# Semaphore clears behind the weight refills, and a blockwise triangular inversion done in column halves, in a four-layer mixed sequence model

**Trace summary.** How to read it: one execution, slowest core, us unless ns; L and a number is a source line. 1 busy time by engine, 2 the same in 40 slices (tenths; PEclk the granted TensorE clock), 3 DMA queues, 4 the chain that set the end, 5 groups by cost and what they waited for, 6 DMA issues and landing times.

```text
span 3403.9 us, 41428 instructions
## 1 busy us (share of the span) xinstructions
PE 3184.4 (94%) x16984; PEld 2479.2 (73%) x16984; DVE 1865.2 (55%) x2766; ACT 1158.7 (34%) x1785; POOL 157.1 (5%) x129
## 2 busy tenths in 40 slices
PE   9968888999899978999989999999999889999999
PEld 6647756888677756888667578788887657878887
DVE  4673455333567755334376754664647665466463
ACT  4331224232333333323254232432334333243232
POOL 0122200000000001000100000100000000010000
PEclk9989999999999989999999999999999999999999
DMA  4110012222211112222311122223222112222322
GB/s 171 62 50 3 18 50 69 93 99 87 82 62 62 62 38 74 99 87 99 120 50 62 50 75 94 92 90 102 86 95 91 62 48 87 92 95 86 106 82 80
DMA packets 41560, 264.84 MB, mean 78 GB/s; under 512 B 4600, under 2 KB 4984, under 8 KB 13980
## 3 DMA queue, kind: packets, MB, share of 16 engines
q1 hardware_dynamic: 41364, 262.18, 22.6%
q10 hardware_dynamic: 8, 0.01, 0.0%
HBM read 260.07 MB, written 3.42 MB: 77 GB/s over the span
## 4 chain that ended last, share of the span: by engine, by line
PE 73%; DVE 8%; ACT 3%; issue 2%; DVEq 0%; ACTq 0%
PE psum L338 22%; PE psum L339 22%; PE psum L340 22%; DVE w_lo L320 1%; PE psum L910 1%; PE psum L919 1%; ACT tiles L940 1%; PE psum L763 1%; PE psum L1838 1%; PE psum L1839 1%; PE psum L1840 1%; DVE tiles L965 1%; DVE tiles L1642 1%; ACT xT L794 1%; PE psum L1750 1%
## 5 line engine op out<-in xcount | busy, mean ns | idle before, releaser
L338 PE MATMUL psum<-hi,w_hi 128*128 128x512 f32 x3672 | 1476.1, 402 | 49.1 <-DVE lo L775 27.1
L339 PE MATMUL psum<-lo,w_hi 128*128 128x512 f32 x3672 | 1456.5, 397 | 0.0
L340 PE MATMUL psum<-hi,w_lo 128*128 128x512 f32 x3672 | 1455.5, 396 | 0.0
L338 PEld LDWEIGHTS psum<-hi,w_hi 128*128 128x128 f32 x3672 | 692.9, 189 | 232.1 <-issue 43.0
L320 DVE TENSOR_TENSOR w_lo<-ring,w_hi 128x1024 fp32r<-128x1024 f32 (+1 forms) x495 | 604.2, 1221 | 430.4 <-ACT w_hi L312 429.7
L312 ACT ACTIVATE w_hi<-ring 128x1024 fp32r<-128x1024 f32 (+1 forms) x495 | 505.2, 1021 | 946.2 <-PE psum L340 884.5
L339 PEld LDWEIGHTS psum<-lo,w_hi 128*128 128x128 f32 x3672 | 693.2, 189 | 169.4 <-issue 5.6
L340 PEld LDWEIGHTS psum<-hi,w_lo 128*128 128x128 f32 x3672 | 692.2, 189 | 169.6
L728 DVE SCALAR_TENSOR_TENSOR xT<-xT,psum 128x512 f32<-128x512 f32 x96 | 66.0, 687 | 239.6 <-PE psum L340 239.6
L940 ACT ACTIVATE tiles<-tiles,small 128x256 f32<-128x256 f32 (+3 forms) x176 | 95.0, 541 | 166.0 <-DVE small L965 165.4
L1518 DVE TENSOR_TENSOR tiles<-tiles 128x512 f32<-128x512 f32 x64 | 44.3, 693 | 180.7 <-ACT tiles L1510 180.7
(11 more groups left out here) (238 smaller groups left out, 2518.8 us busy)
## 6 DMA issues: line engine op xcount, KB each, us to landing
ring<-in_weights SPq DMA_DIRECT2D x211, 1024.0 KB, 4.8
ring<-in_weights SPq DMA_DIRECT2D x28, 704.0 KB, 4.0
ring<-in_weights SPq DMA_DIRECT2D x4, 896.0 KB, 4.5
ring<-in_weights SPq DMA_DIRECT2D x3, 832.0 KB, 4.4
xT<-in_x SPq DMA_DIRECT2D x8, 256.0 KB, 5.9
tiles<-bias_repeated SPq DMA_DIRECT2D x8, 256.0 KB, 7.2
out<-xT SPq DMA_DIRECT2D x8, 256.0 KB, 2.8
held<-in_const SPq DMA_DIRECT2D x1, 1344.0 KB, 7.7
```

What stands on the lines that cost most here:

```text
L338: pe.matmul(out, hi, rhs.hi(first + at), start=(at == 0), stop=False)
L339: pe.matmul(out, hi, rhs.lo(first + at), start=False, stop=False)
L340: last = pe.matmul(out, lo, rhs.hi(first + at), start=False, stop=(at == total - 1))
```

**Old kernel.**

| what | us |
|---|---|
| median of 3 runs (3405.16 to 3405.72) | 3405.43 |
| the profiled execution: its own time | 3405.72 |
| its span, from the first to the last instruction | 3403.9 |
| busy: PE (94%), PE's weight loads (73%) | 3184.4, 2479.2 |
| busy: DVE (55%), ACT (34%), POOL (5%) | 1865.2, 1158.7, 157.1 |
| granted clock of PE, mean | 0.977 |

**Task.**

```python
x = first_block(...)      # layer 0: RWKV-7 time mix and MoBA attention side by side, then an MLP
                          # layer 1: attention in three dilations, then an MLP; layer norms after each
return second_block(...)  # 2 layers: differential attention, retention and a short convolution,
                          # gated and summed, then a gated FFN with a convolution
```

```python
def step(S, inp):
    r_t, w_t, k_t, v_t, a_t, b_t = inp
    sa = jnp.einsum('bhvk,bhk->bhv', S, a_t)
    S = S * w_t[:, :, None, :] + sa[..., None] * b_t[:, :, None, :] + v_t[..., None] * k_t[:, :, None, :]
    return S, jnp.einsum('bhvk,bhk->bhv', S, r_t)
```

**Modification.** In `emit`, SP's order in a stage becomes: refills up to `lead_end` only (not `lead_end + AHEAD`), the stage's loads, refills up to `end + AHEAD`, then the clear, then the stores. In `invert`, a level's 8 chunks are done as two halves of 4, each with its own PSUM banks and its own counts.

```diff
                 if st.lead_end is not None:
-                    k.fill(sp, st.lead_end + AHEAD)
+                    k.fill(sp, st.lead_end)
                 if st.loads is not None:
                     st.loads(sp)
-                st.clear(k, sp)
                 if st.end is not None:
                     k.fill(sp, st.end + AHEAD)
+                st.clear(k, sp)
...
+        part = [slice(0, T // 2), slice(T // 2, T)]
+        own = [range(0, NCHUNK // 2), range(NCHUNK // 2, NCHUNK)]
...
-            if l >= 2:
-                pe.wait_ge(x_ready, t)
-            small_products(pe, bank(l, "p"), level, X).then_inc(p_done, 1)
-            pe.wait_ge(p_copied, l)
-            if l < LEVELS - 1:
-                small_products(pe, bank(l, 0), XT, PR).then_inc(xp_done, 1)
-            small_products(pe, bank(l, 1), PR, XT).then_inc(xp_done, 1)
+            for g in range(2):
+                if l >= 2:
+                    pe.wait_ge(x_ready, n - 2 + g + 1)
+                small_products(pe, bank(l, g, "p"), level, X, own[g]).then_inc(p_done, 1)
+            for g in range(2):
+                pe.wait_ge(p_copied, n + 2)
+                if l < LEVELS - 1:
+                    small_products(pe, bank(l, g, 0), XT, PR, own[g])
+                small_products(pe, bank(l, g, 1), PR, XT, own[g]).then_inc(xp_done, 1)
...
+                act.activation(PR[:, part[g]], bank(l, g, "p")[:, part[g]], ACT.Copy).then_inc(p_copied, 1)
...
+                if l < LEVELS - 1:
+                    dve.tensor_tensor(X[:, w], X[:, w], bank(l, g, 0)[:, w], ALU.add)
+                dve.tensor_tensor(XT[:, w], XT[:, w], bank(l, g, 1)[:, w], ALU.add).then_inc(x_ready, 1)
```

More of the change, by code:

```diff
@@ L1298, in invert, with bank @@
         X, XT, NT, PR, level = self.X, self.XT, self.NT, self.AK, self.level
+        part = [slice(0, T // 2), slice(T // 2, T)]
+        own = [range(0, NCHUNK // 2), range(NCHUNK // 2, NCHUNK)]
         self.i = dict(p_done=p_done, p_copied=p_copied, xp_done=xp_done, x_ready=x_ready)
-        def bank(l, what):
+        def bank(l, g, what):
             p, q = (0, 2) if l % 2 else (2, 0)
-            return self.banks[p] if what == "p" else self.banks[q + what]
+            return self.banks[p + g] if what == "p" else self.banks[(q if g == 0 else p) + what]
         def gpsimd(pool, t):
@@ L1309, in gpsimd @@
             if l >= 2:
-                pool.wait_ge(p_done, l - 1)
+                pool.wait_ge(p_done, 2 * (l - 1))
             pool.tensor_tensor(blocks(level), blocks(NT), spread(k.c(f"up{l}")), ALU.mult).then_inc(level_ready, 1)
         def tensor(pe, t):
-            l = t + 1
+            l, n = t + 1, 2 * t
             if t == 0 and same_stage:
@@ L1319, in tensor @@
             pe.wait_ge(level_ready, l)
-            if l >= 2:
-                pe.wait_ge(x_ready, t)
-            small_products(pe, bank(l, "p"), level, X).then_inc(p_done, 1)
-            pe.wait_ge(p_copied, l)
-            if l < LEVELS - 1:
-                small_products(pe, bank(l, 0), XT, PR).then_inc(xp_done, 1)
-            small_products(pe, bank(l, 1), PR, XT).then_inc(xp_done, 1)
+            for g in range(2):
[7 more added lines that the diff above has]
+                small_products(pe, bank(l, g, 1), PR, XT, own[g]).then_inc(xp_done, 1)
         def scalar(act, t):
             l = t + 1
[L1330 to L1333, removed]
+            for g in range(2):
+                act.wait_ge(p_done, 2 * t + g + 1)
+                if l >= 2:
+                    act.wait_ge(xp_done, 2 * (t - 1) + g + 1)
+                act.activation(PR[:, part[g]], bank(l, g, "p")[:, part[g]], ACT.Copy).then_inc(p_copied, 1)
         def vector(dve, t):
             l = t + 1
[L1337 to L1341, removed]
+            for g in range(2):
+                w = part[g]
+                dve.wait_ge(xp_done, 2 * t + g + 1)
+                if l < LEVELS - 1:
+                    dve.tensor_tensor(X[:, w], X[:, w], bank(l, g, 0)[:, w], ALU.add)
+                dve.tensor_tensor(XT[:, w], XT[:, w], bank(l, g, 1)[:, w], ALU.add).then_inc(x_ready, 1)
         return Work(LEVELS - 1, tensor, scalar, vector, gpsimd)
@@ L1352, in tensor @@
             if t == 0:
-                pe.wait_ge(self.i["x_ready"], LEVELS - 1)
-                pe.wait_ge(self.i["p_copied"], LEVELS - 1)
+                pe.wait_ge(self.i["x_ready"], 2 * (LEVELS - 1))
+                pe.wait_ge(self.i["p_copied"], 2 * (LEVELS - 1))
                 small_products(pe, b4[0], self.tokA, self.XT).then_inc(ta_done, 1)
@@ L1384, in gpsimd @@
             if n == 0:
-                pool.wait_ge(self.i["xp_done"], 2 * LEVELS - 3)
+                pool.wait_ge(self.i["xp_done"], 2 * (LEVELS - 1))
                 pool.memset(S(0), 0.0).then_inc(cleared, 1)
```

**Outcome.** Run time went up by 1.6%.

| | us |
|---|---|
| before, median of 4 runs (3405.16 to 3406.32) | 3405.57 |
| changed, median of 4 runs (3458.49 to 3463.58) | 3461.68 |
| ratio, with its 95% interval | 1.0164 [1.0146, 1.0181] |
| the profiled execution of the changed kernel, its own time and span | 3461.23, 3459.4 |
| its granted clock of PE, mean (before 0.977) | 0.967 |

The changed kernel is 56 us slower. The forecast was 3450.7: the direction is right, the time lies inside the range for 8 in 10 (3441 to 3462) by a hair, and outside the likeliest case's own range (3444 to 3458). The 3462 was the sum of the last rival, whose late refill didn't happen, so it is partly luck that the range holds the time. Between the two profiled executions lie 55.5 us, and those are accounted for here.

A forecast was written before the change was run, and what follows sets the result against it. PE's weight-product matmuls were taken to bound the kernel. 3405.7 + 37.6 (seam waits) + 12.0 (low clock) - 4.3 (inversion) = 3451.0, put at 3450.7 us for the median; range for 8 in 10: 3441 to 3462.

The forecast's parts named there:

- likeliest case: Whole kernel: seam waits and low clock outweigh the inversion's gain, 3450.7 us, own range 3444 to 3458; chance 75%.
- the last rival: Every seam: low clock 2.9 us instead of 2.0, plus one late refill costing some 5 us: 3461 us; chance 9%.
- What bounds the kernel: Whole kernel: PE's weight products; PE standing still costs time in full, time saved on engines beside PE is worth nothing.
- Part 1: Six seams into stages 5 to 10: PE waits for clears behind the last refill, 37.6 us (36 to 39).
- The clock: Behind the six seam waits: PE runs at its lower clock, losing 2.0 us each, 12.0 us; bounds 0 to 17.
- Part 2: Stages 6, 7 and 9: loads go out earlier, two refills behind them; all covered, worth nothing.
- Part 3: Inversion in halves: PE's wait for ACT's copy falls from 0.70 to 0.49 us, 20 times, 4.3 us gained.
- The first: Last refill of each stage: clears hidden, only the inversion's gain left, 3401.1 us; chance 6%, including 2% for mostly hidden.
- A clock that stays up: Six seam waits: PE's clock does not drop across them, 3438.7 us; chance 6%.
- Halves that cost more: Inversion: first copy not hidden, 0.17 us more per level instead of 0.214 less, 3458.4 us; chance 4%.

**Why the prediction held, and where it didn't.**

**What bounds the kernel.** Right: a wait of PE between two stages came back in the time in full, and what the halves cost DVE and ACT, beside PE, shows nowhere in the time.

**Part 1, the chain behind the last refill.** Right in its place, its order and the number of seams. The waits, forecast and measured: 6.2 and 6.72, 7.2 and 8.16, 6.2 and 7.04, 6.1 and 6.34, 5.8 and 6.25, 6.1 and 5.89 us; 37.6 and 40.4 in all, over the upper bound of 39. The largest miss is the starting mark: "at the same instant ACT copies unit 53" took ACT's copy for PE's end, and ACT's eviction of the last product stands in front of it, 0.5 us at each of the three seams that end in a product of the MLP, 1.6 us in all. The next is the entry: PE goes on 0.32 us after the start of the last clear at all six seams, where an estimate of 0.15 was taken, 1.0 us in all. From a refill's issue to the first clear it was 0.4 us five times and 0.7 once, where 0.33 was taken, 0.6 us in all. The pace of the clears evened out (3.2 to 3.6 us for 56 and 4.2 to 4.6 for 74, taken as 3.4 and 4.4), and the two seams behind attention began 0.2 us earlier than read.

**The clock.** This is the term that was mis-sized most: 2.0 us a seam, 12.0 us, where the trace has 18.8, over the bound of 17. In front of dense products it was 1.5 to 2.6 us, as taken from the earlier trace rows; at the seams 7 to 8 and 9 to 10 it was 6.3 and 4.9, beyond the bound of 2.9. I had counted six equal seams and taken the price from waits with dense products close behind, though the work at those two is products of 128x128 and then mostly products of 64 rows or columns. That it is this work which keeps the clock low is not shown: no run changed the work behind a seam alone. The row that could have warned me was there: the low stretch of the earlier trace rows at 1958.6, which begins with attention products (L1677) and not with weight products, is nearly twice as long as the other, and I weighed it less.

The Trainium skill's warning that a trace's records of this clock can be unreliable (TensorE: Matmul & The Clock Gate, Part 1) was set aside in the prediction, and the runs bear that out: with PE kept busy at two seams the records say 1.00 and the time falls by 13 to 14 us.

**Part 2.** Forecast at nothing. No late refill came: ACT's waits for the ring are 8.3 us in the kernel with SP's order alone and 8.3 us in the halves alone, which loads as the kernel before does (7.7 in its own trace). A gain of up to 3 us can't be excluded by the runs.

**Part 3.** Right: 4.3 us forecast, 4.2 in the waits. The time's 4.2 agrees, but with an interval of 1.7 to 7.8 us it could not have told a tenth. The wait of 0.49 us came from one row on another line; the copies took 384 ns. The upper bound, 14 us, was reached by the one experiment that took the shared wait away.

**The rivals.** The first is refuted for the change, and the clear one refill earlier shows that its place decides; where the point lies between a refill 1 us behind PE's last product and one 20 us ahead of it wasn't measured. A clock that stays up is refuted. Halves that cost more are refuted: two tiles of 256 columns cost 0.17 us more of ACT than one of 512 (twice 384 ns against 597), and the kernel is faster for it, because the first one runs beside PE. The Trainium skill (VectorE: DVE Perf Modes, the section on the TRN2 errata) advises tiles of 512 elements or more against a latency that each tile pays; it says so of operands in SBUF, and these copies read PSUM. A cost of that kind is here all the same, but the advice would have been the wrong choice for a copy that PE waits for. The last rival, 3461 us, gives the measured time, but for half of its reason: the clock took 6.8 us more than forecast, not evenly, and the late refill never came. What the clears' waits had been taken too short by, 2.8 us, filled part of its place.

**What to carry to other kernels.**

A queue with time to spare becomes the bound when a count that all engines wait for is put behind one item that waits for the last of their work: look for the last thing ahead of the count, and ask whether it can be issued before the waiter arrives. Splitting a handover in halves pays only as far as each half has a wait of its own; here 4.2 of the 15.6 us came with the halves as proposed, and the rest only with the one index in the wait. And a wait of the matrix engine has two prices, its own length and the lower clock behind it; take the second from a row with the same kind of work behind it, and with a margin: at these two seams it was 6.3 and 4.9 us in the changed kernel, and 4.7 us twice in the kernel with late clears there alone.

**What the runs showed of the hardware.**

- The lower clock behind a wait of 6 to 8 us lasted 2.9 to 5.2 us where dense weight products followed, and 9.6 to 12.9 us where products of 128x128 and mostly of 64 rows or columns did (that this work is the cause is not shown), though PE counts as busy in nearly all of both (12.85 of 12.90 us). Keeping PE in matmuls that nobody needs through most of the wait kept the clock at 1.00.
- A stretch of 3.4 us with the same work stood once at 0.50 and once at 1.00 (12 and 19 matmuls). Such stretches move a run by a microsecond or two each: single runs of the kernel before lay between 3400.0 and 3407.8 us, so that ten runs of one kernel beside thirteen of the other did not tell 2 us between them.
- SP clears one semaphore per 0.06 us: 56 in 3.2 to 3.7 us and 74 in 4.1 to 4.6, where each is recorded with 25 to 37 ns; 112 took 6.3 to 6.8 us and 148 took 8.8.
